# Pooling the last block's second half a tile sooner, and 16-bit compares in seven of fifteen selection rounds

**Profiler page.** One profiled execution on the slowest core, in us unless ns is written; L12 is line 12 of the kernel. 1 busy time (PEld: TensorE's weight loads), 2 busy tenths in 40 slices (PEclk: granted clock), 3 DMA queues, 4 the chain that ended last, 5 costly groups with the idle time before them and its releaser, 6 DMA issues. The chain is left out here.

```text
span 3787.1 us, 54484 instructions
## 1 busy us (share of the span) xinstructions
PE 3546.2 (94%) x19090; PEld 3084.3 (81%) x19090; DVE 2075.4 (55%) x3363; ACT 1883.5 (50%) x3263; POOL 1178.8 (31%) x894
## 2 busy tenths in 40 slices
PE   8999699998999999979984999999999999999993
PEld 6999687666777777757763999999999999999992
DVE  3544455777988888822228644444444444444444
ACT  4343234886888888833331343434343434443433
POOL 1111002886999899933221000000000000000000
PEclk8999899998999999989985999999999999999996
DMA  6444599530222222046552345454545444445448
GB/s 243 158 161 98 166 345 305 109 69 21 57 51 46 46 46 51 9 132 193 178 172 93 110 147 166 144 166 144 166 144 166 144 140 143 160 152 158 154 123 283
DMA packets 361781, 526.40 MB, mean 139 GB/s; under 512 B 38850, under 2 KB 256242, under 8 KB 358654
## 3 DMA queue, kind: packets, MB, share of 16 engines
q1 hardware_dynamic: 333444, 436.08, 38.0%
q0 software_dynamic: 13824, 50.34, 5.5%
q10 hardware_dynamic: 14336, 37.77, 2.6%
HBM read 387.84 MB, written 136.18 MB: 138 GB/s over the span
## 5 line engine op out<-in xcount | busy, mean ns | idle before, releaser
L1497 POOL TENSOR_TENSOR att_pr<-att_e,att_pr 128x512 fp32r<-128x512 f32 x640 | 816.1, 1300 | 323.8 <-ACT att_pr L1350 314.6
L2238 POOL DMA_INDIRECT s_x<-keep_ye,moe_to_add x48 | 90.9, 1893 | 1431.8 <-DVE keep_ye L2464 1422.7
L1415 DVE TENSOR_REDUCE att_mx<-att_m_ps 128x1 f32<-128x512 f32 x640 | 423.5, 682 | 68.9 <-PE att_m_ps L1228 60.5
L2400 DVE TENSOR_TENSOR keep_wl<-keep_raw,keep_wh 128x1024 fp32r<-128x1024 f32 x380 | 440.1, 1221 | 33.5 <-ACT keep_wh L2330 33.5
L2330 ACT ACTIVATE keep_wh<-keep_raw 128x1024 fp32r<-128x1024 f32 x380 | 370.0, 1045 | 123.2 <-PE moe_d_ps L2304 123.2
L1344 ACT ACTIVATE att_e<-att_s_ps 128x512 f32<-128x512 f32 x640 | 378.3, 591 | 68.6 <-PE att_s_ps L1255 35.3
L1350 ACT ACTIVATE att_pr<-att_e 128x512 fp32r<-128x512 f32 x640 | 402.7, 629 | 17.5 <-issue 2.2
L2357 ACT ACTIVATE moe_silu<-moe_a_ps 128x384 f32<-128x384 f32 x128 | 62.8, 491 | 649.4 <-PE moe_u_ps L2277 649.4
L1437 DVE TENSOR_TENSOR att_acc_ps<-att_acc_ps,att_e 128x512 f32<-128x512 f32 x544 | 375.1, 690 | 12.8 <-ACT att_e L1344 7.0
L2440 DVE TENSOR_TENSOR moe_hf<-moe_u_ps,moe_silu 128x384 f32<-128x384 f32 x128 | 71.5, 558 | 536.8 <-ACT moe_silu L2357 536.7
L2275 PE MATMUL moe_a_ps<-moe_xh,keep_wh 128*128 128x384 f32 x1024 | 345.6, 337 | 2.2 <-DVE moe_xl L2408 2.2
(11 more groups left out here) (283 smaller groups left out, 7675.5 us busy)
## 6 DMA issues: line engine op xcount, KB each, us to landing
keep_raw<-w_gate SPq DMA_DIRECT2D x64, 1024.0 KB, 5.1
keep_raw<-w_up SPq DMA_DIRECT2D x64, 1024.0 KB, 7.6
keep_raw<-w_down SPq DMA_DIRECT2D x64, 1024.0 KB, 6.3
inp_raw<-w_ada SPq DMA_DIRECT2D x48, 512.0 KB, 5.6
s_ct<-inp_ct SPq DMA_DIRECT2D x24, 640.0 KB, 3.0
prj_ct<-s_ct SPq DMA_DIRECT2D x6, 2560.0 KB, 10.8
s_kn<-prj_out SPq DMA_DIRECT2D x24, 512.0 KB, 9.4
s_qn<-prj_out SPq DMA_DIRECT2D x24, 512.0 KB, 9.2
```

Source lines behind the costliest of these rows:

```text
L1415: nc.vector.tensor_reduce(mx[:, u % CB, u // CB:u // CB + 1], m_ps[u % MB][:, :], AX, ALU.max).then_inc(max_part, 1)
L1497: nc.gpsimd.tensor_tensor(pr[:, s % RING, 1, :], e[:, s % RING, :], pr[:, s % RING, 0, :].bitcast(F32), ALU.subtract).then_inc(lo_done, 1)
L2400: nc.vector.tensor_tensor(wl[:, s, part, :], raw[:, s, part, :], wh[:, s, part, :].bitcast(F32), ALU.subtract).then_inc(w_lo_done, 1)
```

**Starting point.**

- time, median of 3: 3795.9 us (3795.19 to 3798.47)
- the profiled execution: time, span: 3788.89 us, 3787.1 us
- busy: TensorE, VectorE, ScalarE, GpSimd: 94%, 55%, 50%, 31%
- first to last start of the pooling inputs' products: 52.9 to 424.5 us
- first to last start of selection's compares: 1984.9 to 2029.3 us

**Task.**

```python
h = rmsnorm(x) * (1 + sc1) + sh1
z = h @ w_in                                    # 1184 columns
c_q, c_kv, k_pe, u = jnp.split(z, [384, 640, 672], axis=-1)
att = latent_attention(c_q, c_kv, k_pe, ...)
pool = multiscale_pool(u, w_pool, pool_scale)   # window means of 2, 4, 8, 16 tokens minus u
...
aff = jax.nn.softmax(logits, axis=-1)           # 16 experts
gates, idx = lax.top_k(aff.T, cap)              # cap = tokens / 8 per expert, for each sequence
```

**Modification.** At tile 22 (the first of the last block) TensorE makes both halves of the pooling inputs, one after the other, and at tile 23 none. VectorE takes the second half at the end of tile 22's work and pools it there, ahead of its work for tile 23. At tile 23 the stores of the differences come ahead of those of the latents. In selection the upper 16 bits of the affinities are copied once into a bf16 tile; in rounds 0 to 6 the candidates are cast to bf16 (their lower 16 bits are zero in these rounds) and the compares read the two bf16 tiles.

```diff
@@ in_proj, SyncE
+                if n < TILES - 1:
+                    store_latents()
+                pooled = store_differences(pooled)
+                if n == TILES - 1:
+                    store_latents()
@@ in_proj, VectorE, in the loop over tiles
-                    dve.wait_ge(u_ready, n + 1)
-                    take_u(b, j)
+                    if n < TILES - 1:
+                        dve.wait_ge(u_ready, n + 1)
+                        take_u(b, j)
...
-                    for a in pools_at(b):
+                    for a in pools_at(b) if n < TILES - 1 else ():
                         pool(a, j, n + 1)
+                    if n == TILES - TB:
+                        dve.wait_ge(u_ready, n + 2)
+                        take_u(b, 1)
+                        for a in pools_at(b):
+                            pool(a, 1, n + 2)
@@ in_proj, TensorE
+            def pool_inputs(b, j):
+
+                n = TB * b + j
+                if n >= 2:
+                    pe.wait_ge(u_copied, n - 1)
+                for i in range(UG):
+                    c0 = QL + KVL + ROPE + (j * UG + i) * P
+                    for k in range(KD):
+                        mm = product(u_ps[n % 2][:, i * T:(i + 1) * T], wh[:, k, c0:c0 + P], wl[:, k, c0:c0 + P],
+                                     hh[:, b % 2, k, :], hl[:, b % 2, k, :], k)
+                mm.then_inc(u_ready, 1)
...
-                    if n >= 2:
-                        pe.wait_ge(u_copied, n - 1)
-                    for i in range(UG):
...
-                    mm.then_inc(u_ready, 1)
+                    for a in range(TB) if n == TILES - TB else (j,) if n < TILES - TB else ():
+                        pool_inputs(b, a)
@@ selection
+    SHORT = 7
...
+        aff16 = m.sb("aff16", [P, TILES, E], BF16)
+        cand16 = m.sb("cand16", [P, 2, WAYS - 1, E], BF16)
@@ selection, VectorE, softmax(i)
                 then(nc.vector.tensor_tensor(aff[:, a:b], aff[:, a:b], wide, ALU.mult))
+                high = aff[:, a:b].bitcast(BF16).rearrange("p t (e two) -> p t e two", two=2)[:, :, :, 1]
+                step(nc.vector.tensor_copy(aff16[:, a:b], high))
@@ selection, VectorE, the rounds
+                if i < SHORT:
+                    then(nc.vector.tensor_copy(cand16[:], cand[:, :, 1:]))
                 for a, b in thirds:
-                    t = aff[:, a:b].unsqueeze(2).broadcast_to([P, b - a, WAYS - 1, E])
-                    c = cand[:, int(a > 0), 1:].unsqueeze(1).broadcast_to([P, b - a, WAYS - 1, E])
+                    t = (aff16 if i < SHORT else aff)[:, a:b].unsqueeze(2).broadcast_to([P, b - a, WAYS - 1, E])
+                    c = (cand16[:, int(a > 0)] if i < SHORT else cand[:, int(a > 0), 1:]).unsqueeze(1).broadcast_to([P, b - a, WAYS - 1, E])
                     nc.vector.tensor_tensor(trial[:, a:b], t, c, ALU.is_ge).then_inc(marked, 1)
```

More of the change, by code:

```diff
@@ L266, in _, with store_latents, store_differences @@
                         load_raw("a", len(EARLY) * PAIRS + 2 * late_of(n + 1) + i)
[L267 to L271, removed]
-                for a in pools_at(b):
[L273 to L276, removed]
+                def store_latents():
+                    sp.wait_ge(ct_lo_done, n + 1)
+                    sp.dma_start(w["s_ct"][n].rearrange("p (l c) -> p l c", l=2),
+                                 ct[:, n % 2].bitcast(F32)).then_inc(ct_stored[n % 2], 16)
+                    sp.dma_start(w["s_kr"][:, :, n * P:(n + 1) * P].rearrange("l r t -> r l t"),
+                                 krt[:, n % 2].bitcast(F32)).then_inc(ct_stored[n % 2], 16)
+                def store_differences(pooled):
+                    for a in pools_at(b):
+                        pooled += 1
+                        sp.wait_ge(diff_ready, UG * pooled)
+                        sp.dma_start(w["s_diff"][j * UG:(j + 1) * UG, :, a * T:(a + 1) * T].rearrange("g p t -> p g t"),
+                                     ut[:, a % 2, j, :, PAD:PAD + T]).then_inc(diff_stored[j], 16)
+                    return pooled
+                if n < TILES - 1:
[3 more added lines that the diff above has]
+                    store_latents()
             sp.wait_ge(gates_stored, 64)
```

**After the run.** Run time stayed within half a per cent, up by 0.12%.

The changed kernel took 3799.6 us (median of 20 runs), the kernel before 3794.8 us (20 runs taken beside them): a ratio of 1.0012 with a 95% interval of 1.0007 to 1.0018, or 2.7 to 6.8 us slower. That is within 0.2%, and on the slower side of zero.

The account below looks back on a forecast made before the run. The prediction took a serial tail to set the input projection's end and TensorE's counting to limit selection's gain; +2.7 us and +0.6 us made +3.3 us, 3799 us, 8 times in 10 between 3794 and 3804.

Parts of the forecast that it names:

- the mechanism: Input projection: 48 moved products push everything behind them on VectorE back 5.8 us; poolings and latent chain stay in series.
- Its term: Input projection: later poolings and latents plus two stores instead of one make the kernel 2.7 us slower.
- Selection's term: Selection: 1.6 us gained in seven rounds against 2.25 us of casts and copies, taken as 0.6 us slower.
- the last tile's transposes: End of the input projection: transposes and splitting come last; poolings and that latent chain together take 10.2 us, as before.
- The second term: End of the input projection: two stores behind VectorE's work instead of one add perhaps 0.6 us.
- The price of a compare: Selection: 16-bit operands bring each of a round's three compares from 0.55 us to about 0.35.
- The step that failed: Selection: TensorE's counting follows the compares and isn't shortened, so a round gains only some 0.15 us.
- The extra gain: Selection: the two rounds whose value copies are longest gain 0.45 us instead of 0.15.
- The copies of the affinities: Selection: copying the affinities adds about 0.5 us on the path.

**Why the prediction was right, and where its sum was off.**

The forecast was 3799 us: 3.3 us lost, 2.7 in the input projection and 0.6 in selection. Measured were 3799.6 us and 4.8 us lost (2.7 to 6.8). For the input projection the mechanism held: the moved products delay everything behind them on VectorE by their own time, and poolings and the last tile's latents still follow one another. Its term was too small, 3.8 us measured against 2.7. Selection's term had the wrong sign, a gain of 1.4 us against a loss of 0.6. That these two misses point in opposite directions is luck, and so is part of the nearness of 3799 to 3799.6: inside the two stretches that hold the change the loss is 2.4 us, and the forecast was added to a median of 3 runs that lay 1.1 us above that of the 20.

**The main cause of the loss is where the moved products stand on TensorE.** The change puts the 48 products for the last half ahead of the transposes of the tile before last. With the input projection's part of the change alone, the stretch from that tile's first rope product (the first step of its normalisation on VectorE) to the next stage's first load took 35.05 us, against 31.24 before. With the same 48 products behind those transposes, the rest of the input projection as changed and selection again as before, it took 29.19 us, and the kernel ran 0.12% faster than before (0.02 to 0.21%). The 5.85 us between the two is close to the products' own time (48 at 0.12 us), and it showed on VectorE as an idle wait of 6.44 us in the changed kernel against 0.73 with the products behind. So pooling a tile sooner saves about 2 us of this stretch; its order on TensorE turned that into a loss of 3.8 us.

**Point by point in the input projection, on the clock of the kernel before** (the changed trace less the 2.54 us by which it is late at that first rope product). The forecast added up: first poolings 5.8 us later, a copy of 1.1 us, then the poolings of the second half and the last tile's chain of transposes and splitting, together 10.2 us as before, and the last tile's normalisation of 1.7 us between them; behind all that two stores instead of one, 0.6 us.

| | forecast us | measured us |
|---|---|---|
| first two poolings end | 424.2 | 424.1 |
| last two poolings end | 432.7 | 432.5 |
| last tile normalised | 434.4 | 434.2 |
| last splitting ends | 437.2 | 437.9 |
| next stage's first load (437.9 before) | 440.6 | 441.7 |

VectorE's work up to the last normalisation was right to 0.2 us. Two terms behind it were too small. The first is the last tile's transposes, which had been priced behind a busy TensorE; now the engine has been idle for 9.2 us before them. The windows of the changed kernel (start and end, length, then busy us and instructions of TensorE, weight loads, VectorE, ScalarE and GpSimd, granted clock, DMA share, GB/s):

```profile
427.50:436.70 9.20, 0.08 (x1) 0.00 (x0) 8.68 (x23) 1.24 (x5) 0.00 (x0) 0.68 0.24 85
436.70:438.40 1.70, 1.54 (x6) 1.06 (x6) 0.04 (x1) 0.02 (x1) 0.00 (x0) 0.50 0.01 4
```

and of the kernel before:

```profile
424.80:425.80 1.00, 0.91 (x9) 0.63 (x7) 0.71 (x4) 0.05 (x1) 0.00 (x0) 1.00 0.00 0
```

At a granted clock of 0.50, the 1.2 GHz level, the six transposes took 1.54 us (436.80 to 438.34); at 1.00, the 2.4 GHz level, they took 0.82 (424.89 to 425.71). The Trainium skill, "TensorE: Matmul & The Clock Gate", Part 1, has the engine fall back to 1.2 GHz when it idles; the trace agrees, with 0.50 behind 9.2 us of idling. The second term is the stores: from VectorE's last operation to the next stage's first load it is 3.83 us with the latents' two stores last (440.39 to 444.22), and was 2.76 us with one store of differences last (435.12 to 437.88). That is 1.1 us where 0.6 had been allowed: the second store is issued 0.4 us behind the first, and from the last store's issue to the load it is 3.42 us (440.80 to 444.22) where it was 2.72 (435.16 to 437.88). Why the latents' store is waited for longer was not tested.

**Selection was forecast as a loss of 0.6 us and is a gain of 1.4.** A round compares in three parts on VectorE, TensorE counts the marks behind them, and the forecast set a gain of 0.15 us a round (0.45 in two), 1.6 us in all, against casts and copies of 2.25 us. The price of a compare was right: 354 ns on 16-bit operands where 350 had been taken, 553 before. The step that failed is the claim that TensorE's counting would let only 0.15 us of a round through. The first round with 16-bit compares (timeline of the changed kernel):

```profile
1990.35 0.90 DVE L1999 TENSOR_TENSOR sel_trial<-sel_aff,sel_cand 128x384 bf16<-128x384 bf16 x3
...
1990.85 0.48 PE L2067 MATMUL sel_c_ps<-sel_trial,sel_two 128*128 128x48 bf16 x8 [3.68 <-DVE sel_trial L1999]
...
1991.16 0.81 PE L2067 MATMUL sel_c_ps<-sel_trial,sel_one 128*128 128x48 bf16 x16
...
1992.01 0.26 DVE L2005 SCALAR_TENSOR_TENSOR sel_cand<-sel_c_ps,sel_cand 128x96 f32<-128x96 f32 x1 [0.63 <-PE sel_c_ps L2067]
```

and the same round in the kernel before (the third line is of a narrower window, which shows the last 8 of the 16 products by themselves):

```profile
1984.86 1.50 DVE L1970 TENSOR_TENSOR sel_trial<-sel_aff,sel_cand 128x384 bf16<-128x384 f32 x3
...
1985.94 0.97 PE L2038 MATMUL sel_c_ps<-sel_trial,sel_one 128*128 128x48 bf16 x16
...
1986.41 0.50 PE L2038 MATMUL sel_c_ps<-sel_trial,sel_one 128*128 128x48 bf16 x8
...
1986.95 0.26 DVE L1976 SCALAR_TENSOR_TENSOR sel_cand<-sel_c_ps,sel_cand 128x96 f32<-128x96 f32 x1 [0.46 <-PE sel_c_ps L2038]
```

Of the 24 products that count, the last 16 take 0.81 us now and took 0.97 before, because part of that time had been a wait and not counting: the last 8 started only at 1986.41, right behind the third compare's end at 1986.36, and 0.18 us behind the product ahead of them (1986.23), where the others follow one another at about 0.04. The granted clock is 0.50 in both. The counting now ends 0.72 us behind the last compare (1991.25 to 1991.97), after 0.55 (1986.36 to 1986.91). So of the 0.6 us that three compares save, 0.43 to 0.49 reach the end of the count: from the first compare to the operation that reads the count it is 1.66 us in round 0 and 1.60 in round 1, after 2.09. Less the cast, 0.25 us from start to start, a round went from 3.11 to 2.86 us. The extra gain that was forecast for rounds with long value copies doesn't exist: all rounds before were 3.11 us long, those with copies too. The copies of the affinities cost 0.27 us on the path, not 0.5.

The Trainium skill, "VectorE: DVE Perf Modes", section "The perf-mode tier table", lets a tensor_tensor of 16-bit operands in SBUF run at twice the rate of fp32 and no more. The trace agrees for these operands, whose middle dimensions are broadcast: the whole compare of 384 elements goes from 553 to 354 ns, and the 199 ns saved are close to half of the elements at one a cycle of the page's 0.96 GHz (192 cycles, 200 ns, an estimate by the page's clock).

**The sum.** Inside the two changed stretches (tile 22's first rope product to the next stage's first load, and selection's last maximum to its marks of equality) the loss is 3.8 - 1.4 = 2.4 us; the traces of the whole change and of each half alone agree on these two stretches to 0.05 us. The whole kernel's medians say 4.8 us, with a lower bound of 2.7. The input projection's half alone measured +0.06% and selection's half -0.06%, which sums to nothing, each with an interval of about 0.09% to either side. Code that nothing has touched varies by more than what is missing: from the marks of equality to the end of the span it is 1755.4 us in the profile before, 1761.8 with the whole change, 1763.1 and 1763.3 with either half, 1756.8 with the products behind the transposes; from the next stage's first load to selection's last maximum it is between 1543.0 us, with the whole change, and 1549.5; and the first tile's first rope product starts between 54.3 and 57.3 us in these five. Whether the 2.4 us between the stretches and the medians are such drift or an effect of the change elsewhere stays open; no run was made that could tell it.

**What to carry to other kernels.**

Work that is moved ahead on one engine delays all that stands behind it in that engine's program order. When the next engine waits for a small operation (six transposes here), issue that first and the long filler (48 products) behind it: in this kernel that order decides between 2 us gained and 3.8 us lost up to the next stage's first load. And a counting or reducing step that follows a faster producer may be partly waiting inside its own busy time: before calling it the limit, look whether its duration holds waits. Here 0.16 of the 0.97 us of counting were such a wait, and three quarters of what the compares saved came through where a quarter had been forecast.

**What the runs showed of the hardware.**

Six transposes took 1.54 us behind 9.2 us of idling and 0.82 us behind a run of products. Behind only 3.5 us of idling, in the run with the products behind the transposes of the tile before last, they already took 1.39 us, at a mean granted clock of 0.58:

```profile
427.80:431.30 3.50, 0.11 (x1) 0.00 (x0) 3.25 (x14) 1.24 (x5) 0.00 (x0) 1.00 0.20 73
431.40:432.80 1.40, 1.39 (x6) 0.91 (x6) 0.00 (x0) 0.00 (x0) 0.00 (x0) 0.58 0.00 0
```
